# Who weighs the gathered expert rows of the first token tile: VectorE's quarter moved to TensorE

### What is the reference?

```python
def peer(x, w_pq, subkeys, pu, pv):
    ...                                   # 8 heads x 16 experts chosen for each token
    g = jax.nn.softmax(top_s, axis=-1)
    u = pu[eidx]
    vv = pv[eidx]
    a = jax.nn.gelu(jnp.einsum('thkd,td->thk', u, x).astype(f32))
    return jnp.einsum('thk,thkd->td', (g * a).astype(vv.dtype), vv).astype(x.dtype)
```

### What does the change do?

No row goes to VectorE any more: ScalarE makes a diagonal for each of the 128 rows of the sample tile, and TensorE weighs each of them. VectorE's sum buffer, its 32 operations on it and the addition of it at the tile's end are gone.

```diff
 def on_vector(n, e):
 
-    return n == 0 and e % 4 == 3
+    return False
...
-        acc = at(ACC, DM)
...
                     last = mm(ps[:, BANKS + half, :], diag[:, k, :], slots[k][:, DM + 512 * half:DM + 512 * half + 512],
-                              start=e == 0, stop=e == HK - 1 or (n == 0 and e == HK - 2), skip_group_check=True)
+                              start=e == 0, stop=e == HK - 1, skip_group_check=True)
...
-            def weigh(n, e):
-                k = e % SLOTS
-                dve.wait_ge(w_ok, n * HK + e + 1)
-                if vector_count(0, n * HK + e) == 1:
-                    link_used(v.tensor_scalar(acc, slots[k][:, DM:2 * DM], wslot[:, k:k + 1], None, ALU.mult), n, e)
-                else:
-                    link_used(v.scalar_tensor_tensor(acc, slots[k][:, DM:2 * DM], wslot[:, k:k + 1], acc, ALU.mult, ALU.add), n, e)
-
-            def link_used(ins, n, e):
-                ins.then_inc(used_v, 1)
-                dve.wait_ge(used_v, vector_count(0, n * HK + e))
...
                 v.engine_nop().then_inc(acc_read, 1)
-                if n == 0:
-                    link(v.tensor_tensor(xr[:, t, :], xr[:, t, :], acc, ALU.add))
...
             for g in range(UNITS):
                 dots(0, g)
-                for e in (2 * g - 2, 2 * g - 1):
-                    if g and on_vector(0, e):
-                        weigh(0, e)
                 first_tile(g)
-            for e in (HK - 2, HK - 1):
-                if on_vector(0, e):
-                    weigh(0, e)
             finish(0, 9)
```

### What did one profiled run look like?

One profiled execution on the slowest core, in us unless ns is written; L12 is line 12 of the kernel. 1 busy time (PEld: TensorE's weight loads), 2 busy tenths in 40 slices (PEclk: granted clock), 3 DMA queues, 4 the chain that ended last, 5 costly groups with the idle time before them and its releaser, 6 DMA issues.

```text
span 1348.2 us, 11119 instructions
## 1 busy us (share of the span) xinstructions
PE 1076.6 (80%) x3592; PEld 582.9 (43%) x3592; DVE 838.3 (62%) x1949; ACT 391.8 (29%) x1175; POOL 436.1 (32%) x406
## 2 busy tenths in 40 slices
PE   6829975889989999978799877777676777777776
PEld 5719554655635744435465433323222222222222
DVE  3402236769997576766868799996445545454444
ACT  0202002223344344233423333333223222222222
POOL 1000133323332333323333444344343333343431
PEclk9958977989999999989899989889998999999999
DMA  9767409999999989998989999999999999999996
GB/s 359 204 173 272 189 0 375 423 419 363 401 397 367 370 355 423 348 367 339 389 331 344 336 367 395 395 394 409 421 422 381 424 421 421 422 421 422 421 422 264
DMA packets 72520, 484.22 MB, mean 359 GB/s; under 512 B 7464, under 2 KB 17292, under 8 KB 19216
## 3 DMA queue, kind: packets, MB, share of 16 engines
q0 software_dynamic: 55296, 402.68, 74.0%
q1 hardware_dynamic: 16336, 80.08, 16.1%
q10 hardware_dynamic: 832, 0.77, 0.2%
HBM read 475.79 MB, written 7.71 MB: 359 GB/s over the span
## 4 chain that ended last, share of the span: by engine, by line
PE 39%; DMA 27%; DVE 27%; ACT 4%; issue 2%; POOL 0%; DVEq 0%; ACTq 0%; POOLq 0%
DMA arena<-in_peer_uv,arena 23%; PE ps L1134 18%; DVE arena L1707 11%; PE ps L1145 5%; PE ps L912 4%; DMA arena<-in_spreads 3%; PE ps L905 3%; PE ps L1192 2%; ACT arena L701 1%; DVE arena L1635 1%; DVE arena L1642 1%; ACT arena L707 1%; DVE arena L1636 1%; DVE arena L1684 1%; DVE arena L1682 1%
## 5 line engine op out<-in xcount | busy, mean ns | idle before, releaser
L1134 PE MATMUL ps<-arena 128*128 128x512 f32 x1408 | 677.1, 626 | 209.9 <-ACT arena L707 208.3
L580 POOL DMA_INDIRECT arena<-in_peer_uv,arena x384 | 412.3, 1074 | 708.4 <-PE ps L1134 629.4
L1707 DVE CUSTOM_DVE_ANT_0 arena<-arena 128x1024 f32<-128x1024 f32 x380 | 456.5, 1224 | 233.7 <-DMA arena<-in_peer_uv,arena 230.8
L1134 PEld LDWEIGHTS ps<-arena 128*128 128x128 f32 x1408 | 267.4, 198 | 577.4 <-issue 289.5
L698 ACT ACTIVATE arena<-arena 128x2 f32<-128x2 f32 (+1 forms) x194 | 39.4, 203 | 601.4 <-DVE arena L1707 591.9
L1145 PE MATMUL ps<-arena 128*128 128x256 f32 x576 | 131.4, 381 | 0.7 <-ACT arena L607 0.7
L707 ACT ACTIVATE arena<-arena 128x128 f32<-128x128 f32 x352 | 124.0, 395 | 6.3
L1145 PEld LDWEIGHTS ps<-arena 128*128 128x128 f32 x576 | 110.3, 192 | 31.7 <-issue 17.3
L607 ACT ACTIVATE arena<-ps 128x256 f32<-128x256 f32 (+2 forms) x85 | 39.2, 479 | 253.9 <-PE ps L1145 85.3
L701 ACT ACTIVATE arena<-arena 128x1 f32<-128x1 f32 x384 | 92.3, 287 | 6.4
L912 PE MATMUL ps<-arena 128*128 128x512 f32 x144 | 66.0, 613 | 0.0
(11 more groups left out here) (223 smaller groups left out, 692.8 us busy)
## 6 DMA issues: line engine op xcount, KB each, us to landing
arena<-in_w_in SPq DMA_DIRECT2D x16, 2048.0 KB, 11.3
arena<-in_w_pq SPq DMA_DIRECT2D x8, 2048.0 KB, 12.5
arena<-in_w_out SPq DMA_DIRECT2D x4, 2048.0 KB, 9.2
arena<-in_peer_uv,arena POOLq DMA_INDIRECT x384
arena<-in_state_C SPq DMA_DIRECT2D x1, 2064.0 KB, 49.4
out_new_C_s<-arena SPq DMA_DIRECT2D x1, 2064.0 KB, 11.9
arena<-in_cache_k SPq DMA_DIRECT2D x4, 512.0 KB, 12.1
arena<-in_cache_v SPq DMA_DIRECT2D x1, 2048.0 KB, 8.8
```

The source lines that it names most:

```text
L580: nc.gpsimd.indirect_dma_start(slots[e % SLOTS], None, d["peer_uv"], bass.IndirectOffsetOnAxis(ap=eidx[:, t, e:e + 1], axis=0)).then_inc(l ...
L1134: last = mm(ps[:, BANKS + half, :], diag[:, k, :], slots[k][:, DM + 512 * half:DM + 512 * half + 512], start=e == 0, stop=e == HK - 1 or ( ...
L1707: last = v.tensor_tensor_reduce(slots[k][:, 0:DM], slots[k][:, 0:DM], hn[t], 1.0, 0.0, ALU.mult, ALU.add, aslot[:, k:k + 1])
```

### What were the times without the change?

| what | before |
|---|---|
| time, median of 3 | 1349.67 us |
| profiled execution, its own time | 1350.36 us |
| its span in the trace | 1348.2 us |
| mean granted TensorE clock | 0.937 |
| busy: TensorE, VectorE, ScalarE, GpSimd | 1076.6, 838.3, 391.8, 436.1 us |
| DMA queue q0 (the gathers) | 402.68 MB, 74.0% of the 16 engines' span |
| all DMA | 484.22 MB, mean 359 GB/s |
| gathers issued, first to last | 209.9 to 1322.8 us |
| VectorE's weighing, first to last | 247.9 to 659.0 us |
| sample tile's sum read (L1726) | 664.9 us |

### What happened to the run time?

New time over old: 1.0135, so slower.

| | before | after |
|---|---|---|
| time, median | 1350.66 us (4 runs, 1347.54 to 1352.28) | 1368.59 us (4 runs, 1368.14 to 1368.94) |
| ratio to before | | 1.0135, 95% interval 1.0115 to 1.0155 |
| span of the profiled execution | 1348.2 us | 1365.9 us |
| sum of the sample tile, of prompt tile 0, of prompt tile 1 read at | 664.9, 1020.2, 1340.5 us | 684.9, 1038.1, 1358.2 us |
| mean granted clock | 0.937 | 0.949 |

The kernel is slower by 17.9 us. The sample tile ends 20.0 us later (684.9 - 664.9), the second tile 17.9 us later, the third 17.7 us. All of the loss is made in the sample tile; in this pair of traces some 2 us of it come back in the second.

The account below looks back on a forecast made before the run. The prediction took TensorE to set the pace in the sample tile's stage. Its terms, 16 + 19 - 10 = 25 us slower, gave 1374 us, range 1357 to 1391 us.

Parts of the forecast that it names:

- full stretch: Sample tile's stage from 420 to 540 us, TensorE busy 118.28 of 120 us; all of the extra 16 us is added.
- TensorE sets the pace in the sample tile's stage: From 246 to 660 us, TensorE is busy 371.24 of 414 us, against 310.19 for VectorE.
- 32 rows are 55 us of TensorE: Sample tile's stage: four matmul instructions per row take 1.72 us, so 32 rows add 55 us, about 13% of 414 us.
- About half of the idle time fills: In the stage's other 294 us some 39 us of rows come in; about half shows as added time, 19 us.
- The full stretch gives 16 us, the rest 19 less VectorE's 10: Sample tile's stage: 16 us from 420 to 540 us, 19 us elsewhere, less 10 us of VectorE's weighing, sum 25 us.
- VectorE's relief is worth 10 us: Where VectorE leads in the sample tile's stage, its own weighing falls out of the chain, an estimated 10 us.
- Nothing is given back later: Later stages have no work moved into them and run at the gathers' pace, so none of the loss returns.
- The other side: Sample tile's stage paced by gathers and VectorE; TensorE's rows fit its idle time, about 1341 us; faster given 0.07.

### Why was the prediction right, and which of its terms were off?

The forecast was 1374 us, slower; the kernel took 1368.59 us, 18 us more than before instead of 25.

**The cause.** TensorE's added time makes the loss. With TensorE weighing all 128 rows and VectorE still weighing its 32 too, the kernel was 23.6 us slower than before; with only VectorE's weighing cut to one column it was 5.8 us faster; the difference, 17.8 us, is the measured 18.2 within the noise. With the change made, but TensorE's added matmuls cut to 64 columns in one half, all waits and diagonals kept, it was 2.7 us *faster* than before. So the order of the queues and ScalarE's 32 diagonals are worth some 3 us, and the rest is the matmuls' duration.

**The sum came nearer than its parts.** The forecast had 35 us for TensorE's rows (16 in a full stretch, 19 elsewhere) and 10 us for VectorE's relief. Measured they were 23.6 and 5.8 us. Both were too large, and as they have opposite signs a part of the two errors cancelled: 25 us forecast, 18 measured. That part is luck.

For what follows, the sample tile's stage, from 246 us to the read of its sum, is cut in three at the first matmuls of two of the program's 64 units, unit 24 and unit 44. In the kernel before, the cuts are at 391.4 and 534.8 us and the end at 664.9. Of the 32 rows, 12 fall in the first part, 10 in the middle and 10 in the last.

**"TensorE sets the pace in the sample tile's stage": true of a part.** In the middle of the stage it was busy 138.88 of 143.4 us. In the first third it was busy 126.45 of 145.4 us, and between 340 and 349 us the chain ran through VectorE's dots, routing and weighing. There TensorE took over only when it got the rows, at 138.31 of 142.3 us.

**"32 rows are 55 us of TensorE": right for the new rows, too high for the busy time.** Between 246 us and the end of the tile TensorE's busy time rose from 376.13 to 417.18 us, by 41. In that stage the mean of one weighing matmul fell from 642 to 607 ns, as the lines of that stage show, before and after:

```profile
L1134 PE MATMUL ps<-arena 128*128 128x512 f32 x362 | 181.6, 642 | 42.1 <-ACT arena L707 42.1
```

```profile
L1133 PE MATMUL ps<-arena 128*128 128x512 f32 x488 | 225.2, 607 | 20.6 <-ACT arena L706 20.6
```

Busy time for one is 0.502 us before (181.6 / 362) and 0.461 after. Over the 362 old ones that is 15 us, about the 14 us that were missing. The granted clock, 0.96 of full over the stage before and 0.99 after, goes with it. As it has two levels, 1.2 and 2.4 GHz, these means stand for an estimated 34 us at the lower level before and 9 us after, and so for at most some 12 us of TensorE's time; what makes up the rest is open. The forecast priced the new rows at the full clock and did not count that the old ones get faster when TensorE stands still less.

**"About half of the idle time fills": right in sum, wrong in place.** TensorE's idle time fell from 42.8 to 21.3 us. But 15 of these 21.5 us were filled in the first third (19.0 to 4.0) and only 4 in the last (19.3 to 15.3). In the first third VectorE ran behind by its own work: it waited for TensorE once, for 7.1 us. There the rows filled the gaps whether or not VectorE was relieved. With all 128 rows on TensorE and VectorE still weighing its 32, TensorE's idle time there was 4.7 us; with only VectorE's weighing cut to one column it was still 15.8. In the last third VectorE waited 33.5 us for TensorE, and the three gaps of TensorE around 588 us (1.72, 5.09 and 3.20 us) are the same with and without the change. Each of them begins with a matmul of TensorE whose result VectorE or ScalarE takes in before it turns to the next rows.

**"The full stretch gives 16 us, the rest 19 less VectorE's 10": the first term was twice too large.** With the change made only in the middle third the kernel was 8.4 us slower. That third is 143 us long where the forecast's full stretch was 120 us, and its 10 rows are 17.2 us at the forecast's price. It grew by 12.3 us, as TensorE became busier by 13.8 us only and its idle time fell by 1.5. The end of the sample tile then moved by 10.9 us and that of the second tile by 9.1. With the change made only before unit 24 the kernel was 3.4 us faster; only from unit 44 on, 13.5 us slower. The rest of the stage thus gives 10.1 us with VectorE's relief, near the forecast 9, but as a small gain and a large loss, so that this agreement is luck in part. The mis-sized term is the middle one: 8.4 instead of 16.

**"VectorE's relief is worth 10 us": 5.8 measured.** Its 1.28 us operations counted where VectorE led the chain: with VectorE's weighing cut to one column, 4.5 us were gained in the first third, 0.4 in the middle and 0.9 in the last.

**"Nothing is given back later": nearly.** The end of the sample tile moved by 20.0 us, that of the second tile by 17.9, that of the third by 17.7. About 2 us came back while the second tile still had routing on VectorE and the DMA share was below 1.00, from 0.89 to 0.97 between 660 and 900 us before, so that the gathers did not set the pace of all of it as the forecast had it. What gave the 2 us back was not tested. With the change made only from unit 44 on none came back (12.1, 12.0 and 12.2 us).

**The other side.** A stage paced by the gathers, with 1341 us, would have needed TensorE's rows to be free. They are in the first third, where the gathers ran at 407 GB/s with a DMA share of 1.00. Over the whole stage the rate fell from 381 to 365 GB/s, as the same rows came over a longer time. The forecast read 415 GB/s, from 960 to 1160 us, as the third tile's; that stretch still holds 60 us of the second tile, and the third tile alone ran at 421 to 422.

### What carries over to other kernels?

The idle time of an engine is room for more work where the engine that it waits for runs behind by its own work: there the added work only uses up the wait. With VectorE's load as before, 12 more rows took TensorE's idle time in the first third from 19.0 to 4.7 us, and the third got no longer. Where the gap is a round trip that starts at the engine's own instruction, work put ahead of it moves the whole trip: the gap of 5.09 us stayed 5.09 us. What told the two apart here was whether VectorE had itself been waiting for TensorE: 7.1 us in the first third, 33.5 us in the last. A change made of one rule over a long stage is best split by stretch: here 12 of 32 rows were better off on TensorE (1346.04 us against 1349.6) and the other 20 were not, which one time for the whole change hides.

### What did the runs show of the hardware?

TensorE's clock follows what it did just before, and a busier engine gets back part of what it is given. Slices of 10 us of the kernel before (length, TensorE busy, granted clock, DMA share, GB/s):

```profile
260.00:270.00 10.00, 6.19 (x17) 1.00 1.01 426
270.00:280.00 10.00, 7.89 (x19) 0.66 1.01 424
280.00:290.00 10.00, 10.00 (x36) 1.00 1.01 424
```

And of the kernel after:

```profile
260.00:270.00 10.00, 10.00 (x32) 1.00 1.02 428
270.00:280.00 10.00, 10.00 (x35) 1.00 1.02 427
```

In the slice after one with 3.8 us of idle time the clock is down to a mean of 0.66, a mixture of its two levels, 1.2 and 2.4 GHz; in the kernel after, without the idle time, it stays at 1.00. In the first third the granted clock rose from 0.94 to 1.00, and there 12 rows at 1.72 us, 20.6 us, made TensorE busier by only 11.9 us. The Trainium skill, "TensorE: Matmul & The Clock Gate", section "What's actually happening", states that the default state is throttled and that activity releases the throttle. These slices agree, with 0.66 beside 1.00. No kernel here kept TensorE active without adding rows, so the clock's share is read from the traces and was not isolated.

The memory side moved 421 to 422 GB/s with a DMA share of 1.01 in the third tile before, and 407 in the first third of the sample tile of the kernel after, with the 2 MB weight loads between the gathers. The Trainium skill, "DMA: Bandwidth & Descriptors", section "Where 436 GB/s comes from", names 435 GB/s as the ceiling of the fabric. The trace agrees: 422 GB/s over 100 us of the third tile, and at most 428 in the slices of 10 us above, lie just under it.
